# The merge of the GLA and attention branches computed with tokens stationary, then transposed

**Trace summary.** How to read it: one execution, slowest core, us unless ns; L and a number is a source line. 1 busy time by engine, 2 the same in 40 slices (tenths; PEclk the granted TensorE clock), 3 DMA queues, 4 the chain that set the end, 5 groups by cost and what they waited for, 6 DMA issues and landing times.

```text
span 1888.8 us, 31588 instructions
## 1 busy us (share of the span) xinstructions
PE 1721.9 (91%) x11595; PEld 1552.3 (82%) x11595; DVE 1260.1 (67%) x1876; ACT 711.2 (38%) x1061; POOL 625.8 (33%) x414
## 2 busy tenths in 40 slices
PE   3999999999999998799779999999999999959990
PEld 1899999988899985677668999998889998747770
DVE  1347876555577756899763677745548786679995
ACT  1333331444200003588753333225440000248883
POOL 2244433432355460111114334433224446211102
PEclk9999999999999999799979999999999999979995
DMA  7427883212265586999864222222115557399985
GB/s 295 93 81 258 304 289 111 71 57 74 84 204 172 177 283 226 346 399 402 299 171 130 63 62 62 71 65 65 58 50 184 174 173 250 108 321 387 402 325 189
DMA packets 277172, 355.78 MB, mean 188 GB/s; under 512 B 53888, under 2 KB 186384, under 8 KB 276016
## 3 DMA queue, kind: packets, MB, share of 16 engines
q1 hardware_dynamic: 239760, 273.66, 43.8%
q10 hardware_dynamic: 29792, 53.08, 8.0%
q0 software_dynamic: 7488, 27.27, 3.9%
HBM read 320.06 MB, written 67.44 MB: 205 GB/s over the span
## 4 chain that ended last, share of the span: by engine, by line
PE 76%; DVE 6%; issue 5%; DMA 3%; ACT 3%; DVEq 3%; POOL 1%; POOLq 1%; ACTq 0%; SPq 0%; PEldq 0%
PE ps L2073 47%; PE ps L2584 6%; PE ps L2161 3%; PE ps L2462 3%; PE ps L2602 2%; PE ps L2088 2%; DVE w_lo L1968 2%; DMA raw<-in_w_ada 2%; PE ps L2364 2%; PE ps L2351 2%; PE ps L2381 2%; POOL w_lo L873 1%; DVE xT_lo L1973 1%; DVEq L1971 1%; PE ps L2147 1%
## 5 line engine op out<-in xcount | busy, mean ns | idle before, releaser
L871 POOL CAST w_hi<-raw 128x1024 fp32r<-128x1024 f32 (+1 forms) x173 | 165.6, 957 | 769.9 <-PE ps L2073 495.2
L2073 PE MATMUL ps<-hT_hi,w_hi 128*128 128x320 f32 x1728 | 401.4, 313 | 4.7 <-POOL w_lo L873 1.8
L2073 PE MATMUL ps<-hT_hi,w_lo 128*128 128x320 f32 x1728 | 393.5, 309 | 0.0
L2073 PE MATMUL ps<-hT_lo,w_hi 128*128 128x320 f32 x1728 | 393.4, 309 | 0.0
L873 POOL TENSOR_TENSOR w_lo<-raw,w_hi 128x1024 fp32r<-128x1024 f32 (+1 forms) x173 | 374.8, 2167 | 25.0 <-issue 0.2
L2073 PEld LDWEIGHTS ps<-hT_hi,w_hi 128*128 128x128 f32 x1728 | 286.7, 188 | 15.6 <-issue 9.7
L2073 PEld LDWEIGHTS ps<-hT_hi,w_lo 128*128 128x128 f32 x1728 | 288.9, 188 | 0.0
L2073 PEld LDWEIGHTS ps<-hT_lo,w_hi 128*128 128x128 f32 x1728 | 288.8, 188 | 0.0
L904 POOL DMA_INDIRECT xg<-h_scratch,sidx x32 | 51.2, 1601 | 335.1 <-PE ps L2575 217.1
L1730 DVE SCALAR_TENSOR_TENSOR ps<-raw,condT,ps 128x512 f32<-128x512 f32 x192 | 135.8, 752 | 8.0
L1223 ACT ACTIVATE sg<-ps 128x640 f32<-128x640 f32 x32 | 22.6, 705 | 308.9 <-PE ps L2073 304.3
(11 more groups left out here) (345 smaller groups left out, 3248.3 us busy)
## 6 DMA issues: line engine op xcount, KB each, us to landing
raw<-in_w_in SPq DMA_DIRECT2D x104, 512.0 KB, 4.1
raw<-in_w_ada SPq DMA_DIRECT2D x90, 512.0 KB, 6.2
expert_scratch<-in_zeros SPq DMA_DIRECT2D x16, 2048.0 KB, 10.7
raw<-in_w_exp_down SPq DMA_DIRECT2D x36, 512.0 KB, 10.7
raw_more<-in_w_exp_gate SPq DMA_DIRECT2D x68, 256.0 KB, 7.8
raw_more<-in_w_exp_up SPq DMA_DIRECT2D x68, 256.0 KB, 9.7
expert_scratch<-yo ACTq DMA_DIRECT2D x32, 512.0 KB, 6.4
raw<-in_w_exp_gate SPq DMA_DIRECT2D x60, 256.0 KB, 8.5
```

What stands on the lines that cost most here:

```text
L871: nc.gpsimd.tensor_copy(hi[:, 0:n], raw[:, slot, 0:n])
L2073: ins = mm(ps[0:m, 2 * b + c, 0:HT], w[:, k * m:(k + 1) * m], act_pair[h][:, chunk0 + k, HT * c:HT * (c + 1)], start=(k == 0 and i == 0), ...
```

**Timings so far.**

| what | before |
|---|---|
| time, median of 3 runs (range) | 1892.66 us (1889.2 to 1893.09) |
| the profiled execution's own time | 1890.69 us |
| its span | 1888.8 us |
| PE busy | 1721.9 us, 91% of the span |
| PE weight load busy | 1552.3 us, 82% |
| DVE busy | 1260.1 us, 67% |
| ACT busy | 711.2 us, 38% |
| POOL busy | 625.8 us, 33% |
| mean granted TensorE clock | 0.963 of full speed |

**Computes.**

```python
# h: (640, 1024), the modulated norm of x. y_a, y_b, y_c: (640, 512), the conv, GLA and attention branches
m_a, m_b, m_c = last three 1024-wide column blocks of h @ w_in
z = (jax.nn.sigmoid(m_a) * (y_a @ w_branch[0])
     + jax.nn.sigmoid(m_b) * (y_b @ w_branch[1])
     + jax.nn.sigmoid(m_c) * (y_c @ w_branch[2]))
x = x + gt1 * (z @ w_out)
```

**Patch.** The eight blocks of 128 features become two halves (`hf`) of 512 features. In each, the four products are computed with a token tile stationary (128 columns of `hT` or `yT`) and 512 feature columns of the weight moving, into one PSUM bank for each of the five token tiles. A weight unit now holds two contraction chunks of 512 columns, and there are 24 units of 1024 columns in a layer in the merge (before: 16 of 1024 and 16 of 512). Sigmoid, product and sum work on 128x512 tiles with tokens on the partitions (`zt`, `sgC`). The `z` rows are then transposed on TensorE, four 128x128 blocks for each tile and half (`turn_z`), and `take_z` adds branch A's part, which was stored with features on the partitions, and splits the sum. The turns of the first half stand between the units of the second half; those of the second half stand after the first and the second of the output units. Of the first gate units, tiles 0 and 1 are run between the last attention steps, the others after them. The ring of raw slots carries the same bytes in a new order.

```diff
-GATE_B = {(PAIRS, 0): range(0, 2), (PAIRS, 2): range(2, 4), (PAIRS, 3): range(4, 6), (PAIRS, 4): range(6, 8)}
+GATE_B = {(PAIRS, 0): (0, (0, 1)), (PAIRS, 2): (1, (0, 1)), (PAIRS, 3): (2, (0,)), (PAIRS, 4): (2, (1,))}
+MERGE = [(w, j) for w in ("mB", "yB", "mC", "yC") for j in range(4 if w[0] == "m" else 2)]
+PIECES_AT = (2, 1, 1, 2, 1, 1, 2, 1, 2, 1, 2, 0)
+
+
+def merge_units(what):
+
+    return 4 if what[0] == "m" else 2
+
+
 ORDER += [("Q", 0), ("mA", 0), ("yA", 0)] + [DENSE[s] for s in STEPS if s in DENSE]
-ORDER += [(w, n) for n in range(KC) for w in ("mB", "yB", "mC", "yC")]
+ORDER += [(w, hf * merge_units(w) + j) for hf in range(2) for w, j in MERGE]
...
+def merge_events():
+
+    tiles = lambda what, hf: [(what, hf, t) for t in range(PT)]
+    events = [e for what in ("mB", "yB", "mC", "yC") for e in tiles(what, 0)]
+    events += [("turn", 0, t) for t in range(3)] + tiles("mB", 1) + [("turn", 0, 3), ("turn", 0, 4)]
+    events += [e for what in ("yB", "mC", "yC") for e in tiles(what, 1)] + [("turn", 1, t) for t in range(TILES)]
+    return events
+
+
+EVENTS = merge_events()
...
+        def z_bank(hf, t):
+
+            return 5 + (t % 2 if hf else 0)
...
+                elif what in ("mB", "mC"):
+                    hf, j = divmod(i, 4)
+                    col = (C_MB if what == "mB" else C_MC) + 512 * hf
+                    sp.dma_start(slot.rearrange("p (k n) -> p k n", k=2), w_in_u[:, ds(l * KC + 2 * j, 2), col:col + 512]).then_inc(landed, 16)
...
-                    pool.wait_ge(s_z, SET + (l + 1) * KC)
+                    pool.wait_ge(s_z, z_done(l, 1, PT))
...
+                def gates(what, hf):
+
+                    dst = zt[hf] if what == "mB" else sgC[hf]
+                    for t in range(TILES):
+                        wait_projected(act, l, what, hf, t)
+                        A(dst[:, t, :], ps[:, t, :], ACT.Sigmoid).then_inc(s_sig, 1)
...
+                def branch(what, hf, t):
+
+                    gate = zt[hf] if what == "yB" else sgC[hf]
+                    dve.wait_ge(s_sig, gate_done(l, what, hf, t))
+                    wait_projected(dve, l, what, hf, t)
+                    ins = V.tensor_tensor(gate[:, t, :], gate[:, t, :], ps[:, t, :], ALU.mult)
+                    if what == "yC":
                         dve.drain()
-                        add_piece(n, i)
-                    dve.drain()
-                    dve.wait_ge(s_sig, SET + g + 1)
-                    dve.wait_ge(s_used, SET + l * UNITS + UNIT["yB", n] + 1)
-                    V.tensor_tensor(in_two(zacc[:, :]), in_two(sg[:, 0, :]), two(merge_pair(n, 1)), ALU.mult).then_inc(s_zm, 1)
-                    dve.drain()
-                    dve.wait_ge(s_zAl, SET + 16 * (l * KC + n + 1))
-                    V.tensor_tensor(zacc[:, :], zacc[:, :], zA[:, :], ALU.add).then_inc(s_zAu, 1)
-                    for i in range(2, MOD_PIECES):
-                        dve.drain()
-                        add_piece(n, i)
-                    dve.wait_ge(s_sig, SET + g + 2)
-                    dve.wait_ge(s_used, SET + l * UNITS + UNIT["yC", n] + 1)
-                    V.tensor_tensor(in_two(sg[:, 1, :]), in_two(sg[:, 1, :]), two(merge_pair(n, 3)), ALU.mult).then_inc(s_zm, 1)
-                    dve.drain()
-                    V.tensor_tensor(zacc[:, :], zacc[:, :], sg[:, 1, :], ALU.add)
-                    dve.drain()
-                    V.tensor_copy(zT_hi[:, n, :], zacc[:, :])
-                    dve.drain()
-                    V.tensor_tensor(zT_lo[:, n, :], zacc[:, :], zT_hi[:, n, :].bitcast(F32), ALU.subtract).then_inc(s_z, 1)
-                    if n % (KC // 2) == KC // 2 - 1:
-                        add_rows(l, 1 + n // (KC // 2))
+                        ins = V.tensor_tensor(zt[hf][:, t, :], zt[hf][:, t, :], gate[:, t, :], ALU.add)
+                    ins.then_inc(s_zm, 1)
+
+                def take_z(hf, t):
+
+                    dve.drain()
+                    if t == 0:
+                        dve.wait_ge(s_zAl, SET + 16 * (2 * l + hf + 1))
+                    dve.wait_ge(s_mt, event(l, "turn", hf, t))
+                    ks_, cs = slice(4 * hf, 4 * hf + 4), slice(t * P, (t + 1) * P)
+                    V.tensor_tensor(zs[:, ks_, cs], ps[:, z_bank(hf, t), :].rearrange("p (k n) -> p k n", k=4), zs[:, ks_, cs], ALU.add)
+                    dve.drain()
+                    V.tensor_copy(zT_hi[:, ks_, cs], zs[:, ks_, cs])
+                    dve.drain()
+                    V.tensor_tensor(zT_lo[:, ks_, cs], zs[:, ks_, cs], zT_hi[:, ks_, cs].bitcast(F32), ALU.subtract).then_inc(s_z, 1)
+
+                for hf in range(2):
+                    for i, (what, j) in enumerate(MERGE):
+                        if hf and 1 <= i <= TILES:
+                            take_z(0, i - 1)
+                        for piece in pieces_of(hf, i):
+                            dve.drain()
+                            add_piece(*piece)
+                        if what[0] == "y" and j == 1:
+                            dve.drain()
+                            for t in range(TILES):
+                                branch(what, hf, t)
+                    add_rows(l, 1 + hf)
+                for t in range(TILES):
+                    take_z(1, t)
...
+            def out_unit(l, n):
+
+                u = UNIT["out", n]
                 ring = ring_of(u)
                 pe.wait_ge(s_split, SET + l * UNITS + u + 1)
-                for kk in range(2):
-                    k = 2 * j + kk
-                    cols = slice(512 * kk, 512 * kk + 512)
-                    for t in range(TILES):
+                for t in range(TILES):
+                    if n == 0:
+                        pe.wait_ge(s_zm, branch_done(l, "yC", 1, t))
+                    pe.wait_ge(s_z, z_done(l, n // 2, t))
+                    for kk in range(2):
+                        k = 2 * n + kk
                         for i, (w, h) in enumerate(passes(ring)):
-                            ins = mm(ps[:, bank(t), :], act_pair[h][:, k, t * P:(t + 1) * P], w[:, cols],
+                            ins = mm(ps[:, t, :], zT[h][:, k, t * P:(t + 1) * P], w[:, 512 * kk:512 * kk + 512],
                                      start=(k == 0 and i == 0), stop=(k == KC - 1 and i == 2))
-                        if tile_done is not None and k == KC - 1 and t < PT:
-                            ins.then_inc(tile_done, 1)
+                    if n == 3 and t < PT:
+                        ins.then_inc(s_out_tile, 1)
                 ins.then_inc(s_used, 1)
+
+            def bank_free(l, what, hf, t):
+
+                if what == "mB" and hf:
+                    pe.wait_ge(s_zm, branch_done(l, "yC", 0, t))
+                elif what == "mC":
+                    pe.wait_ge(s_zm, branch_done(l, "yB", hf, t))
+                elif what[0] == "y":
+                    pe.wait_ge(s_sig, gate_done(l, what, hf, t))
+                elif t == 0:
+                    pe.wait_ge(s_sce, SET + (l + 1) * PAIRS * TILES)
+                elif t == PT:
+                    pe.wait_ge(s_yc, SET + (l + 1) * 4)
+
+            def merge_unit(l, what, hf, j, tiles=range(TILES), kks=range(2)):
+
+                nj = merge_units(what)
+                u = UNIT[what, hf * nj + j]
+                act_pair, chunk0 = {"m": (hT, 0), "y": (yT, 4 if what == "yB" else 8)}[what[0]]
+                ring = ring_of(u)
+                pe.wait_ge(s_split, SET + l * UNITS + u + 1)
+                for t in tiles:
+                    if j == 0:
+                        bank_free(l, what, hf, t)
+                    for kk in kks:
+                        k = 2 * j + kk
+                        for i, (w, h) in enumerate(passes(ring)):
+                            ins = mm(ps[:, t, :], act_pair[h][:, chunk0 + k, t * P:(t + 1) * P], w[:, 512 * kk:512 * kk + 512],
+                                     start=(k == 0 and i == 0), stop=(k == 2 * nj - 1 and i == 2))
+                    if t == PT:
+                        ins.then_inc(s_used, 1)
+                    elif j == nj - 1:
+                        ins.then_inc(s_mt, 1)
+
+            def turn_z(l, hf, t):
+
+                pe.wait_ge(s_zm, branch_done(l, "yC", hf, t))
+                if hf and t >= 2:
+                    pe.wait_ge(s_z, z_done(l, 1, t - 2))
+                elif hf or t:
+                    pe.wait_ge(s_z, z_done(l, 0, PT if hf else t - 1))
+                for k in range(4):
+                    ins = tr(ps[:, z_bank(hf, t), k * P:(k + 1) * P], zt[hf][:, t, k * P:(k + 1) * P], ident)
+                ins.then_inc(s_mt, 1)
...
-                        if b == 0:
-                            pe.wait_ge(s_sce, SET + (l + 1) * PAIRS * TILES)
-                        feature(l, "mB", 0, merge_pair(0, 0), hT, chunks=GATE_B[p, b])
+                        j, kks = GATE_B[p, b]
+                        merge_unit(l, "mB", 0, j, range(2), kks)
                 weigh(PAIRS - 1, PT)
 
 
```

(157 more changed lines are left out.)

**After the run.** The kernel now needs 0.54% more time.

| | before | after |
|---|---|---|
| median of all runs (range) | 1891.3 us (1886.53 to 1893.09, 6 runs) | 1900.04 us (1896.27 to 1903.89, 6 runs) |
| ratio after / before, 95% interval | | 1.0054 [1.0039, 1.0069] |
| the profiled execution's own time | 1890.69 us | 1896.27 us |
| its span | 1888.8 us | 1894.5 us |
| PE busy, matmuls | 1721.9 us, 11595 | 1722.0 us, 10811 |

The kernel became 0.5% slower, some 10 us. (Medians of before differ by a microsecond or two between the sets of runs; ratios are to the runs made together.) The profiled execution of after is the fastest of its six runs, so its trace shows less than the usual loss. TensorE has 784 instructions fewer (864 matmuls fewer, 80 transposes more) and is busy for the same time.

The account below looks back on a forecast made before the run. TensorE was taken as the bound; -3 + 4.4 + 1.4 - 2 + 1 + 2 gave at most +3.8 us a layer, +2 to +7 for two layers. Taking +2.5, it forecast 1895 us, range 1886 to 1903.

Parts of the forecast that it names:

- Fewer, longer matmuls: Merge products, per layer: 1152 matmuls of 320 columns become 720 of 512, from 169.6 to 166.6 us, 3 us won.
- 40 transposes: Added on TensorE per layer: 40 transposes of 128x128, priced from eight taking 0.87 us, 4.4 us.
- Switching between matmuls and transposes: Seven places per layer where matmuls alternate with transposes, each 0.2 us over the dense rate, about 1.4 us added.
- Old waits gone: Merge: most of some 2 us of TensorE waiting for splits or VectorE goes, since five banks work in turn.
- The fourth gate unit, whose load waits for a VectorE piece: Merge start: the fourth mB unit would be ready near 517 us, TensorE wanting it at about 516; +1 us.
- The last turn: End of the merge: the last turn waits for VectorE's third take, about 2 us added per layer.
- The predicted sum: Whole change, per layer: +3.8 us at most, about +1 if the two new waits shrink.
- a change within 0.2%: Whole kernel: time stays within 0.2% of before, chance 0.42.
- a loss above it: Whole kernel: slower by over 0.2%, chance 0.34.

**Why the time rose, and how far the prediction of 1895 us was right.**

**The main cause is a round trip on the critical path at the end of the merge:** TensorE turns a tile into a PSUM bank, VectorE takes it out, and only then can TensorE use the bank again. The last token tile of `z` can be turned only when VectorE has taken the tile two before it out of the same PSUM bank, and nothing stands between those two turns except one other turn of 0.44 us. TensorE idled 3.7 us there in each layer, and behind the wait its granted clock fell to half in three of the four cases traced, which cost up to 2.7 us more. The change was 0.54% slower than the kernel before (ratio 1.0054 [1.0039, 1.0069], and 1.0053 [1.0035, 1.0071] when repeated). With a third PSUM bank for the turned tiles, so that three tiles and not two are turned ahead of the second output unit, and with nothing left out, it measured 1890.5 us, ratio 1.0001 [0.9991, 1.0011]: the loss was gone.

Point by point, for one layer:

- **Fewer, longer matmuls: predicted -3.0 us, measured -4.3.** 432 matmuls of 320 columns took 63.59 us, and 324 of 512 columns took 74.38 us, so 1152 x 0.1472 = 169.6 us became 720 x 0.2296 = 165.3. The prediction took 0.231 us for the new shape, from 90 matmuls of 20.83 us that held some 0.2 us of a slower start (the first 30 behind the modulation sums take 7.09 us, the next 30 take 6.88). The columns streamed are the same in both, so all that is won is 10 ns for each of the 432 instructions that went.
- **40 transposes: predicted +4.4 us, measured +4.4** (four take 0.44 us). Doing every transpose twice, where no round trip is exposed, cost 7.5 us in two layers, of 8.7 at that rate: they are paid nearly in full. So the new tiling and its transposes cancel: over the stretches that the change touches, from the first gate portion in attention to the last `out` unit of the first output tile in both layers, TensorE was busy for 434.6 us against 433.0, and that 1.6 us is one fall of the clock.
- **Switching between matmuls and transposes: predicted +1.4 us, measured 0.** Thirty matmuls between two turns took 6.88 us, the dense rate.
- **Old waits gone: predicted -2 us, measured -0.9 and -1.8.** PE idled 1.2 us in the merge stretch of the first layer before and 0.3 after; in the second, 2.3 and 0.5.
- **The fourth gate unit, whose load waits for a VectorE piece: predicted +1 us, measured 0.** It was split at 517.1 us and TensorE ran through without a gap.
- **The last turn: predicted +2 us, measured 3.7 of idle time, and more behind it.** This is the step that was mis-sized. The prediction gives its 2 us no working; the three VectorE instructions of a take are about that long together when nothing stretches them (0.69, 0.43 and 0.69 us, with gaps), but the third took 2.7 us, because GpSimd was splitting the next weight unit at that moment. Then come the fall of the clock, 0 to 2.7 us, of which the prediction had nothing, and 0.8 us of a longer wait for the last split (1.5 against 0.7 us): the cast and subtraction of the second to last unit took 1.50 and 2.77 us on GpSimd where they had taken 1.04 and 2.40.

The predicted sum was +1 to +3.8 us a layer; the traced stretches gave +3.9 and +4.0 in one execution and 12.1 for both layers in another, and the medians of the timed runs lay 8.7 and 11.4 us apart. The sign and the range of the prediction held (1886 to 1903, with 1900 measured), its likeliest value did not: it went for the low end of its own sum, +2.5 us of +2 to +7 (twice +3.8 is 7.6), and gave more chance to a change within 0.2% (0.42) than to a loss above it (0.34). That the top of the sum, +3.8 us a layer, comes so near the traced +3.9 is luck: the first layer's matmuls, switching and gate unit were 3.7 us cheaper than reckoned, and the old waits, the last turn and the last split 3.6 us dearer.

How a VectorE instruction of 0.69 us becomes one of 2.7 is seen with VectorE and GpSimd side by side, in the kernel after (timelines of DVE and of POOL):

```profile
681.52 0.69 DVE L1817 TENSOR_TENSOR zT_lo<-zs,zT_hi 128x512 fp32r<-128x512 f32 x1
683.84 0.69 DVE L1813 TENSOR_TENSOR zs<-ps,zs 128x512 f32<-128x512 f32 x1 [1.62 <-PE ps L2208]
684.60 0.43 DVE L1815 CAST zT_hi<-zs 128x512 fp32r<-128x512 f32 x1
685.10 2.67 DVE L1817 TENSOR_TENSOR zT_lo<-zs,zT_hi 128x512 fp32r<-128x512 f32 x1
```

```profile
683.50 1.04 POOL L926 CAST w_hi<-raw 128x1024 fp32r<-128x1024 f32 x1 [3.88 <-PE ps L2161]
684.68 2.55 POOL L928 TENSOR_TENSOR w_lo<-raw,w_hi 128x1024 fp32r<-128x1024 f32 x1
```

The subtraction, begun at 685.10, ends 0.5 us after GpSimd's instruction; both of its operands are in SBUF. The sum of L1813, with one operand in PSUM, never took over 0.69 us. With cast and subtraction reading from PSUM, all 20 subtractions took 0.69 us, the wait before the last turn fell to 2.0 us, and the kernel measured 1890.3 us, ratio 0.9998 [0.9987, 1.001]. The Trainium skill, page "SBUF — State Buffer", section "Who interferes with whom", says that a VectorE instruction with two SBUF inputs contends with a GpSimd one that reads SBUF, that the ports which the two engines share are an exclusive lock, and that the order of issue decides who is blocked. The traces here agree: 0.69 us alone, and 2.67 us where GpSimd's instruction had begun 0.4 us earlier.

The third bank alone and the take through PSUM alone both bring back the whole 10 us, although the idle time before the last turn went to 0 in one and to 2.0 us in the other. The traces say how, against the repeated run of the change, whose touched stretches took 449.9 us. The third bank brought them to 438.1: 1.2 us less in the merge, 10.6 us less in the output stretches, of which 6.7 are idle time of TensorE and 3.9 are busy time, since no clock fell. The take through PSUM brought them to 440.8: 2.9 us less in the merge, where its shorter takes end short waits, 3.4 us less of the wait before the last turn, and one fall of the clock of 2.7 us less. So that the two come out alike is a coincidence of sizes. Both together gave 1886.3 us, ratio 0.9982 [0.997, 0.9994], with the touched stretches at 434.9 us against 437.8 before: the new tiling is worth about 3 us once no round trip is exposed. How often the clock falls in runs that were not traced is open, and with it how the last 2 or 3 us of the loss divide between waits and clock.

**What to carry to other kernels.**

When a product is retiled to longer moving operands at an equal number of columns, price only what falls per instruction (here 432 instructions x 10 ns a layer net) and set against it every transpose that the new layout needs; in this kernel the two were equal. Then look for the place where the producer, the turn and the take run out of other work: at that place the latency of one round trip, and not any engine's throughput, is the price. Here one more buffer, which also let one turn move ahead of a block of other work, paid for it. Take the durations of that round trip from moments when the neighbouring engines are as busy as they will be there.

**What the runs showed of the hardware.**

- The clock of TensorE fell from 2.4 to 1.2 GHz behind waits of only 3.7 us that followed a long dense stretch, and did so not every time: in three of four such waits of the change, both waits of 3.1 us with every transpose doubled, and one of two waits of 2.0 us with the take through PSUM. In the eight output stretches with no wait of that length (the kernel before and the three with a third bank, two layers each; their longest wait is 1.5 us) it stayed at 1.00. Matmuls of 512 columns started 0.43 us apart in place of 0.23 us; the cost was 1.6 to 2.7 us an occurrence in the change. In each case, those without a fall too, transposes stood right before the wait. By stretch in the kernel after, second layer, where the wait ends at 1604.2 (from and to, length, busy time and instructions of PE, its weight loads, DVE, ACT and POOL, then granted clock, DMA share, GB/s):

```profile
1600.00:1604.00 4.00, 0.55 (x6) 0.31 (x3) 3.70 (x3) 0.00 (x0) 3.40 (x2) 1.00 1.04 401
1604.00:1606.00 2.00, 1.77 (x7) 1.60 (x8) 1.69 (x4) 0.00 (x0) 0.00 (x0) 0.58 1.03 393
1606.00:1608.00 2.00, 2.00 (x7) 1.57 (x6) 1.76 (x4) 0.00 (x0) 0.00 (x0) 0.57 1.09 373
1608.00:1610.00 2.00, 2.00 (x11) 1.62 (x10) 0.26 (x1) 0.00 (x0) 0.00 (x0) 1.00 0.62 32
```

- A cast from SBUF to SBUF is stretched too: that of a take took 0.43 us mostly and 2.52 us beside a split, in the run with a third bank. Read from PSUM it took 0.69 us in all 20 cases, so it is slower alone and safer beside GpSimd.
- Four transposes of 128x128 float32 blocks cost 0.44 us in a dense stream of matmuls, with nothing added at the change of kind.
